# A mixture-of-experts step: expert outputs added into the token rows by the scatter itself, a one-pass last stage, and a seventh slot for raw weights

**Profiler page.** The page is one execution under the profiler, slowest core; times in us unless marked ns, Lnnn a source line. Parts: engine busy times, 40 slices in busy tenths (PEclk is TensorE's granted clock), DMA queues, the critical chain, the costliest instruction groups (busy, mean ns, idle before and its releaser), DMA issues. The chain is left out here.

```text
span 3494.5 us, 48993 instructions
## 1 busy us (share of the span) xinstructions
PE 3177.3 (91%) x17509; PEld 2563.8 (73%) x17510; DVE 1239.0 (35%) x1745; ACT 967.8 (28%) x1330; POOL 1034.5 (30%) x797
## 2 busy tenths in 40 slices
PE   8999999999999998988999957889989899898980
PEld 8999999999999975667887845546557566464740
DVE  3322222100111135883212253425244444343457
ACT  4000000000000024771101124445445545354452
POOL 3444444444443410234445523111111111111110
PEclk9999999999999998999999978999999999999995
DMA  4112111212222284215435537889797979979798
GB/s 154 56 56 69 56 56 56 69 62 70 89 83 62 87 295 159 69 42 183 158 126 163 166 136 261 334 332 381 274 397 275 396 307 348 392 280 391 290 379 361
DMA packets 312563, 691.92 MB, mean 198 GB/s; under 512 B 26600, under 2 KB 155192, under 8 KB 269747
## 3 DMA queue, kind: packets, MB, share of 16 engines
q1 hardware_dynamic: 259892, 587.84, 46.1%
q10 hardware_dynamic: 36011, 64.05, 4.9%
q0 software_dynamic: 16576, 38.90, 3.2%
HBM read 666.70 MB, written 87.43 MB: 216 GB/s over the span
## 5 line engine op out<-in xcount | busy, mean ns | idle before, releaser
L295 PE MATMUL p_z<-hT_hi,p_w_hi 128*128 128x384 f32 x2256 | 755.9, 335 | 2.4 <-DVE p_xs L432 2.4
L296 PE MATMUL p_z<-hT_lo,p_w_hi 128*128 128x384 f32 x2256 | 754.5, 334 | 0.0
L297 PE MATMUL p_z<-hT_hi,p_w_lo 128*128 128x384 f32 x2256 | 754.4, 334 | 0.0
L2220 DVE TENSOR_TENSOR e_w_lo<-expert_raw,e_w_hi 128x2048 fp32r<-128x2048 f32 x160 | 365.4, 2292 | 198.9 <-ACT e_w_hi L2088 198.0
L295 PEld LDWEIGHTS p_z<-hT_hi,p_w_hi 128*128 128x128 f32 x2256 | 424.0, 188 | 2.7 <-DVE p_xs L432 2.7
L297 PEld LDWEIGHTS p_z<-hT_hi,p_w_lo 128*128 128x128 f32 x2256 | 424.0, 188 | 0.0
L296 PEld LDWEIGHTS p_z<-hT_lo,p_w_hi 128*128 128x128 f32 x2256 | 424.0, 188 | 0.0
L277 POOL TENSOR_TENSOR p_w_raw<-p_w_raw,gain 128x1024 f32<-128x1024 f32 x96 | 182.3, 1899 | 672.1 <-issue 332.5
L2088 ACT ACTIVATE e_w_hi<-expert_raw 128x2048 fp32r<-128x2048 f32 x160 | 306.3, 1916 | 240.5 <-PE e_gu L1930 129.2
L1754 POOL COPY e_gather_idx<-e_table 128x2 int32 (+1 forms) x33 | 10.4, 314 | 828.2 <-PE e_t L1861 629.8
L283 POOL TENSOR_TENSOR p_w_lo<-p_w_raw,p_w_hi 128x1024 fp32r<-128x1024 f32 x96 | 237.7, 2476 | 7.7
(11 more groups left out here) (386 smaller groups left out, 4831.3 us busy)
## 6 DMA issues: line engine op xcount, KB each, us to landing
expert_raw<-w_ei SPq DMA_DIRECT2D x256, 1024.0 KB, 9.9
expert_raw<-w_eo SPq DMA_DIRECT2D x128, 1024.0 KB, 11.5
p_w_raw<-w_in SPq DMA_DIRECT2D x96, 512.0 KB, 3.9
m_w_raw<-w_out SPq DMA_DIRECT2D x64, 512.0 KB, 4.3
d_k<-cache_k SPq DMA_DIRECT2D x8, 2048.0 KB, 14.5
d_v<-cache_v SPq DMA_DIRECT2D x8, 2048.0 KB, 10.2
rows_back<-expert_rows SPq DMA_DIRECT2D x12, 1024.0 KB, 15.8
n_x<-x SPq DMA_DIRECT2D x9, 1024.0 KB, 5.1
```

The lines of the kernel that those rows point to most:

```text
L295: pe.matmul(out, w_hi[:, k, :], x_hi[:, xk, cols], start=(k == 0), stop=False)
L296: pe.matmul(out, w_hi[:, k, :], x_lo[:, xk, cols], start=False, stop=False)
L297: mm = pe.matmul(out, w_lo[:, k, :], x_hi[:, xk, cols], start=False, stop=(k == KT - 1))
L2220: dve.tensor_tensor(w_lo[:, s, :], raw[:, r, :], w_hi[:, s, :], ALU.subtract).then_inc(lo_done[r], 1)
```

**Timings so far.**

| | us |
|---|---|
| time, median of 3 (lowest to highest) | 3501.55 (3498.55 to 3505.98) |
| the profiled execution's own time | 3496.16 |
| its span | 3494.5 |
| TensorE matmul busy | 3177.3 (91%) |
| VectorE busy | 1239.0 (35%) |
| ScalarE busy | 967.8 (28%) |
| DMA read / written | 666.70 MB / 87.43 MB |

**Reference program.**

```python
def hier_moe(h, ...):          # h = rms_norm(x); 32 experts, 2 chosen for each token
    ...
    xs = hf[tok_s]                                   # rows gathered by expert
    gate, up = jnp.split(lax.ragged_dot(xs, w_ei, sizes), 2, axis=-1)
    ys = lax.ragged_dot(jax.nn.silu(gate) * up, w_eo, sizes)
    y = jnp.zeros_like(hf).at[tok_s].add(ys * w_s[:, None])
x = x + y
y_out = rms_norm(x, norm_final)
```

**Change tried.** The scatters add their rows into `x1` in DRAM (`compute_op=ALU.add`) and `expert_rows` is gone; the two rows of one token fall into different groups. The last stage loads one tile per 128 tokens, squares it in one pass and scales it in one pass; all its loads are issued by SyncE after the last scatter has landed. The ring of raw slots has 7 in place of 6, so slots 0 to 4 are used twice by a group and slots 5 and 6 once. In SMALL groups VectorE copies the scatter's indices after the activation, where it did so before it. In the other groups VectorE now waits for the previous scatter at its end.

```diff
-RAW = 6
+RAW = 7
...
+def slot_uses(u):
+
+    return sum(v % RAW == u % RAW for v in range(UIN + UOUT))
...
                 def load(g, ex, u):
                     r = u % RAW
-                    sp.wait_ge(lo_done[r], 2 * g + u // RAW + 1)
+                    sp.wait_ge(lo_done[r], slot_uses(u) * g + u // RAW + 1)
...
-                sp.dma_start(x_back[:], io.x1[RAW * P:(RAW + 1) * P, :]).then_inc(x1_loaded, 16)
+                all_pairs = pairs(sp, MAXG)
                 for u in range(RAW):
-                    sp.wait_ge(lo_done[u], 2 * count + 1)
-                    sp.dma_start(raw[:, u, :], io.x1[u * P:(u + 1) * P, :]).then_inc(raw_loaded[u], 16)
-                all_pairs = pairs(sp, MAXG)
+                    sp.wait_ge(lo_done[u], slot_uses(u) * count + 1)
+                    c.hold(sp)
+                    if u < AHEAD:
+                        sp.sem_inc(raw_loaded[u], 16)
+                for u in range(AHEAD):
+                    sp.wait_ge(lo_done[u], slot_uses(u) * count + 2)
+                c.hold(sp)
+                sp.dma_start(g_final, io.norm_final.to_broadcast([P, D])).then_inc(g_loaded, 16)
                 sp.wait_ge(y_stored, 16 * (count + all_pairs))
                 c.hold(sp)
-                for u in range(AHEAD):
-                    sp.wait_ge(lo_done[u], 2 * count + 2)
-                    for n in range(TOPK):
-                        rows = slice(n * TOK + u * P, n * TOK + (u + 1) * P)
-                        sp.dma_start(rows_back[:, n, u, :], io.expert_rows[rows, :]).then_inc(rows_loaded[u], 16)
-                for u in range(RAW):
-                    sp.wait_ge(raw_loaded[u], 32 * count + 16)
-                c.hold(sp)
-                sp.wait_ge(x1_loaded, 16)
+                for t in range(NT):
+                    sp.dma_start(final_tiles[t], io.x1[t * P:(t + 1) * P, :]).then_inc(sums_loaded[t], 16)
...
-                halves_of_rows = io.expert_rows.rearrange("r (h n) -> (r h) n", h=2)
+                halves_of_rows = io.x1.rearrange("r (h n) -> (r h) n", h=2)
...
                                 ap=twice_idx[:, 0:1].bitcast(U32), axis=0), in_=y[:, 0, 0:D // 2], in_offset=None,
-                                bounds_check=2 * TOPK * TOK - 1, oob_is_err=False).then_inc(y_stored, 16)
+                                bounds_check=2 * TOK - 1, oob_is_err=False, compute_op=ALU.add).then_inc(y_stored, 16)
...
-                            pool.indirect_dma_start(out=io.expert_rows, out_offset=bass.IndirectOffsetOnAxis(
+                            pool.indirect_dma_start(out=io.x1, out_offset=bass.IndirectOffsetOnAxis(
                                 ap=row_idx[:, r:r + 1].bitcast(U32), axis=0), in_=y[:, r, :], in_offset=None,
-                                bounds_check=TOPK * TOK - 1, oob_is_err=False).then_inc(y_stored, 16)
+                                bounds_check=TOK - 1, oob_is_err=False, compute_op=ALU.add).then_inc(y_stored, 16)
...
                         if kind == SMALL:
+                            activate_small()
                             dve.wait_ge(y_free, g + 1)
                             for h in range(2):
                                 part = slice(h * FEW, (h + 1) * FEW)
                                 dve.tensor_copy(twice_idx[part], twice[part, ds(g, 1), 2 + h:3 + h].rearrange("p a b -> p (a b)")).then_inc(twice_ready, 1)
-                            activate_small()
                         else:
-                            dve.sem_inc(twice_ready, 2)
...
+                            dve.wait_ge(y_free, g + 1)
+                            c.hold(dve)
+                            dve.sem_inc(twice_ready, 2)
...
             @block.vector
             def _(dve):
...
+                dve.wait_ge(g_loaded, 16)
+                for t in range(NT):
                     dve.wait_ge(root_done, t + 1)
...
+                    dve.reciprocal(rstd[:, t:t + 1], total[:, t:t + 1]).then_inc(rstd_done, 1)
                     dve.wait_ge(rstd_done, t + 1)
...
+                    dve.scalar_tensor_tensor(tiles[t], tiles[t], rstd[:, t:t + 1], g, ALU.mult, ALU.mult).then_inc(ready, 1)
...
                 def square(t):
...
+                    act.wait_ge(sums_loaded[t], 16)
+                    if t > 0:
+                        act.wait_ge(squared, t)
+                    act.activation(junk[:], tiles[t], ACT.Square, accum_out=total[:, t:t + 1]).then_inc(squared, 1)
...
                 square(0)
                 for t in range(NT):
...
+                    act.wait_ge(squared, t + 1)
+                    act.activation(total[:, t:t + 1], total[:, t:t + 1], ACT.Sqrt, bias=c.eps[:], scale=1.0 / D).then_inc(root_done, 1)
                     if t + 1 < NT:
                         square(t + 1)
...
+                    act.wait_ge(ready, t + 1)
+                    act.dma_start(io.y_all[t * P:(t + 1) * P, :], tiles[t]).then_inc(stored, 16)
```

More of the change, by code:

```diff
@@ L1571, in load_unit, with phase_experts @@
     eng.dma_start(raw[:, r, :].rearrange("p (a n) -> p a n", a=w.shape[1]), w).then_inc(raw_loaded[r], 16)
-def phase_experts(c, raw, raw_loaded, x_back, w_hi, w_lo, rows_back, rows_loaded):
+def phase_experts(c, raw, raw_loaded, w_hi, w_lo, whole_units, g_final, g_loaded, final_tiles, sums_loaded):
     nc, io, sem = c.nc, c.io, c.sem
@@ L1649, in phase_experts @@
         HC = DE // 2
-        y_free, x1_loaded = sem("e_y_free"), sem("e_x1_loaded")
+        y_free = sem("e_y_free")
         def group_count(eng):
@@ L1775, in _ @@
                     pool.iota(rows[:, k * NT:(k + 1) * NT, 0], pattern=[[P, NT]], base=0, channel_multiplier=1).then_inc(consts, 1)
-                    pool.iota(rows[:, k * NT:(k + 1) * NT, 1], pattern=[[P, NT]], base=k * TOK, channel_multiplier=1).then_inc(consts, 1)
+                    pool.iota(rows[:, k * NT:(k + 1) * NT, 1], pattern=[[P, NT]], base=0, channel_multiplier=1).then_inc(consts, 1)
                 pool.affine_select(out=tri[:], in_=tri[:], compare_op=ALU.is_gt, fill=0.0, base=0, pattern=[[1, P]],
@@ L1784, in _ @@
                     for h in range(2):
-                        pool.iota(rows[:, k * NT:(k + 1) * NT, 4 + h], pattern=[[2 * P, NT]], base=2 * k * TOK + h, channel_multiplier=2).then_inc(consts, 1)
+                        pool.iota(rows[:, k * NT:(k + 1) * NT, 4 + h], pattern=[[2 * P, NT]], base=h, channel_multiplier=2).then_inc(consts, 1)
                 pool.wait_ge(consts, 17)
@@ L1911, in out_begin @@
                         if r == 0:
-                            pe.wait_ge(lo_done[u % RAW], 2 * g + u // RAW + 2)
+                            pe.wait_ge(lo_done[u % RAW], slot_uses(u) * g + u // RAW + 2)
                         pe.wait_ge(y_kept, 4 * (g + here) + m + 1)
@@ L2016, in up_small @@
                             if u < AHEAD:
-                                pe.wait_ge(lo_done[u % RAW], 2 * g + u // RAW + 2)
-                                unit = rows_back[:, 0, u % SPL, :]
+                                pe.wait_ge(lo_done[u % RAW], slot_uses(u) * g + u // RAW + 2)
+                                unit = whole_units[:, u % SPL, :]
                             else:
-                                pe.wait_ge(raw_loaded[u % RAW], 32 * g + 16 * (u // RAW) + 16)
+                                pe.wait_ge(raw_loaded[u % RAW], 16 * (slot_uses(u) * g + u // RAW + 1))
                                 unit = raw[:, u % RAW, :]
@@ L2085, in split_hi @@
                     r, s = u % RAW, u % SPL
-                    act.wait_ge(raw_loaded[r], 32 * g + 16 * (u // RAW) + 16)
+                    act.wait_ge(raw_loaded[r], 16 * (slot_uses(u) * g + u // RAW + 1))
                     act.wait_ge(used[s], 3 * g + u // SPL + 1)
@@ L2091, in copy_whole @@
                     r, s = u % RAW, u % SPL
-                    act.wait_ge(raw_loaded[r], 32 * g + 16 * (u // RAW) + 16)
+                    act.wait_ge(raw_loaded[r], 16 * (slot_uses(u) * g + u // RAW + 1))
                     act.wait_ge(used[s], 3 * g + u // SPL + 1)
-                    act.activation(rows_back[:, 0, s, :], raw[:, r, :], ACT.Copy).then_inc(lo_done[r], 1)
+                    act.activation(whole_units[:, s, :], raw[:, r, :], ACT.Copy).then_inc(lo_done[r], 1)
                 def keep_rows_hi(tile, r, quads):
@@ L2119, in product_done @@
                     def product_done(u):
-                        act.wait_ge(lo_done[u % RAW], 2 * g + u // RAW + 2)
+                        act.wait_ge(lo_done[u % RAW], slot_uses(u) * g + u // RAW + 2)
                     def activate_small():
@@ L2437, in _, with phase_final @@
                 used_groups(dve, group_count(dve), body)
-def phase_final(c, early, first_rows, first_loaded):
+def phase_final(c, tiles, sums_loaded, g, g_loaded):
     nc, io, sem = c.nc, c.io, c.sem
-    DEEP = 3
-    HD = D // 2
-    NE, NF = len(early), len(first_rows)
     with ExitStack() as mem:
[L2447 to L2468, removed]
-        with nc.Block() as block:
```

(49 more changed lines are left out.)

**Predicted.** The prediction took VectorE to bound the last stage, and TensorE and DMA alternately the expert stage. Last stage -33, adds +18 and seventh slot -10 summed to -25 us, giving 3476 us, range 3448 to 3506.

**After the run.** The kernel needs nearly the same time, 0.43% more.

The changed kernel took 3512.7 us (median of 12 runs, 3508.72 to 3518.51), the one before 3499.62 us (12 runs beside them). The ratio is 1.0043, with a 95% interval of 1.0036 to 1.0051: slower, by about 13 us. The profiled execution has a span of 3513.7 us.

A forecast was written before the change was run, and what follows sets the result against it.

The forecast's parts named there:

- The last stage: After the expert stage: without VectorE's additions a tile takes 3.4 us instead of 7.2, ending near 3461, 33 us gained.
- The adds: Expert stage: scatters also read 18.9 MB, 49 us of DMA if all in full stretches; about 18 us lost, some hidden.
- The seventh slot: Expert stage: saves one 1 MB load, 2.7 us, at some six hand-overs from TensorE-bound to DMA-bound stretches; about 10 us gained.
- the shorter reach across the group's end: Expert stage: slots 0 to 4 come free later; counted within the about 10 us gain, without its own size.
- The longer landing: Expert stage scatters: landing, 8.5 us in the median, even doubled mostly fits within a group of about 40 us.
- The rival: Full expert-stage stretches: adding scatters take DMA three to four times as long, costing some 70 us, ending near 3530; slower 0.14.

**Why the prediction was wrong.**

The forecast was 3476 us, faster, as a sum of three terms: 33 us gained in the last stage, 18 us lost to the adds, 10 us gained by the seventh slot. Measured was 3512.7 us against 3499.62 us. The kernel is slower because the adds cost 41 us, more than the 38 us that the last stage gave back, and the seventh slot as it was assigned cost 12 us more. The terms of the adds and of the slot failed, by 23 and 22 us.

- **The last stage, right.** A tile was to take root, reciprocal, scaling and store, 3.4 us where it took 7.2; the trace of the changed kernel shows 3.3. With six slots and scatters that overwrite, so that of the three terms only this one is left, the kernel took 3459.89 us against 3498.18 us: 38 us gained, for 33. By the profile the stage's first square waits for TensorE's sequencer at the barrier, and starts 16.5 us after the last scatter's issue (3457.75 to 3474.29).
- **The adds, mis-sized, and the main cause.** They were put at 18 us: an added read of 18.9 MB takes 49 us of DMA, and only a part of it was to fall where DMA is the limit, some of that hidden behind TensorE. With six slots the adds cost 41 us (3459.89 to 3500.9). GpSimd's DMA queue is busy for 10.9% of the 16 engines' time in place of 7.9% (36 us in 1190 us) with almost the same packets and bytes. So 49 us for the whole read was not too low, and the step that failed is that some 30 us of it would cost nothing. The loss falls behind the scatters of large groups: with six slots the time from a scatter of one or two tiles of 128 rows to the next group's scatter grew by 51 us over 13 such intervals, and the other 18 together by nothing (-4 us). The groups of two tiles, with TensorE 95% busy around one of them, took 2 us longer in six: there nothing was lost, as forecast. But a large group's scatter runs at its end, when the next group's weights are being loaded, and ScalarE's waits for such loads grew from 107 to 155 us. Delaying the release after every overwriting scatter by 3.6 us cost nothing. By exclusion, then, it is the time that the adds take from the weights on the DMA engines; why the smaller scatters of SMALL groups cost nothing stays open.
- **The seventh slot, wrong in sign.** It was to save one 1 MB load at each hand-over from a stretch that TensorE limits to one that DMA limits; the shorter reach across the group's end was named and taken as a small discount. It was the larger effect: the slot costs 26 us with overwriting scatters (3459.89 to 3486.1), and 12 us on top of the adds (3500.9 to 3512.7). A group has 12 units; in 7 slots handed out by number, unit 0 of the next group takes the slot of unit 7, only 5 units back, where 6 slots gave 6 everywhere. With overwriting scatters, DMA falls to 0.19 for 5 us at the end of a SMALL group. Moving the reach of 5 into the group brought nothing (3514.51 us with adds); giving the seventh slot to unit 6 alone, so that no reach is below 6, brought 3454.44 us in place of 3486.1 us with the same overwriting scatters. There the cause is the assignment and not the seventh slot. With adding scatters this assignment was not run; that the 12 us have the same cause is inferred, not shown.
- **The longer landing, right.** It was to fit within a group for the most part. A release 3.6 us later after every plain scatter changed 3459.89 us to 3457.64 us: nothing lost.
- **The rival, right in place and not in kind.** It named adds in full stretches, three to four times as long as plain scatters, and 3530 us. The adds were dearer than the 18 us, but their 36 us of engine time is less than the 49 us of one more pass over the bytes, and it took the slot's loss as well to make the kernel slower.

In sum, -38 + 41 + 12 = +15 us for a measured +13. The adds alone used up what the last stage gave (3500.9 us against 3498.18 us, a ratio of 1.0006), and the slots' order made the kernel slower.

**What to carry to other kernels.**

More slots in a ring don't mean that loads run further ahead: count for each unit how many units back its slot was last used, and look at the smallest number, above all where a group's length isn't a multiple of the number of slots. A reduction that moves into the scatter saves the later pass but was paid for here in DMA time, at the moment the scatter runs; look at what is being loaded in that stretch before assuming that another engine hides it. Where two parts of a change are separable, cross them: the changed kernel and three runs gave the last stage 38 us, the adds 27 to 41 us and the slots 12 to 26 us, which neither the total nor any one run could.

**What the runs showed of the hardware.**

The profile counts no bytes for what an adding scatter reads. With six slots the whole program read 647.83 MB and wrote 87.43 MB both with adding and with overwriting scatters, while from 2200 to 3390 us GpSimd's queue (32.83 MB against 33.33 MB) took 10.9% of the engines' time against 7.9%: the bytes counted don't tell the cost, the share does. The Trainium skill, "DMA: Bandwidth & Descriptors", in its rules for kernel authors, says that an accumulate reads its destination and writes it later; the higher share at equal bytes agrees with that. The weight loads beside it also landed later: 11.0 us in the median against 9.4 for units 0 to 7 of a group, 13.3 against 11.6 for units 8 to 11. GpSimd also spends longer to issue one: 1.6 us in the changed kernel for a tile of a FULL or PAIR group where the plain one took 1.0 us.
